# Feed-forwards that stream x plainly into an accumulator written in runs, and out-projections that restore the token order

## What was changed

`multiply` takes the two walks, of the streamed operand and of the accumulator, from a function of the block k. In feed-forwards 0, 1 and 2, from tile 2 on, x is streamed plainly and the accumulator is written with `rows_from_passes`, in runs of 4 floats that are 64 bytes apart, so that the tokens lie permuted in the bank and then in mid. Blocks 0 and 1 of mid keep the order of the tokens. In the out-projections of these feed-forwards the blocks from 2 on are put back in order: for odd output blocks mid is read with `rows_from_passes` (runs 64 bytes apart) and the accumulator written plainly; for even ones mid is read plainly and the accumulator written with `passes_from_rows`, in runs of 4 floats that are 272 bytes apart. Blocks 0 and 1 are still walked with `by_rows` on both sides. Nothing else changes.

```diff
--- before.py
+++ after.py
@@ -1304,20 +1304,40 @@
             def by_rows(ap):
                 return ap.rearrange("p (i j e) -> p j i e", e=4, j=4)
 
-            def multiply(ps, n, source, cols, k0=0, k1=KU, first=True, last=True, ready=None, before_last=None, middles=()):
+            def plain(ap):
+                return ap
+
+            def rows_from_passes(ap):
+                return ap.rearrange("p (i j e) -> p j i e", e=4, j=4)
+
+            def passes_from_rows(ap):
+                return ap.rearrange("p (j i e) -> p i j e", e=4, j=4)
+
+            def multiply(ps, n, source, cols, k0=0, k1=KU, first=True, last=True, ready=None, before_last=None, middles=(),
+                         order_of=None):
 
                 hi, lo = source
-                walk = by_rows if ps.shape[-1] == T else lambda ap: ap
-                into = walk(ps)
+                if order_of is None:
+                    usual = (by_rows, by_rows) if ps.shape[-1] == T else (plain, plain)
+
+                    def order_of(k):
+                        return usual
+
+                def streamed(part, k):
+                    return order_of(k)[0](part[:, k, cols])
+
+                def into(k):
+                    return order_of(k)[1](ps)
+
                 if ready is None and before_last is None and not middles:
                     pe.wait_ge(hi_split, n + 1)
                     for k in range(k0, k1):
-                        nc.tensor.matmul(into, block_of(w_hi, n, k - k0), walk(hi[:, k, cols]), start=first and k == k0, stop=False)
+                        nc.tensor.matmul(into(k), block_of(w_hi, n, k - k0), streamed(hi, k), start=first and k == k0, stop=False)
                     pe.wait_ge(lo_split, n + 1)
                     for k in range(k0, k1):
-                        nc.tensor.matmul(into, block_of(w_lo, n, k - k0), walk(hi[:, k, cols]), start=False, stop=False)
+                        nc.tensor.matmul(into(k), block_of(w_lo, n, k - k0), streamed(hi, k), start=False, stop=False)
                     for k in range(k0, k1):
-                        mm = nc.tensor.matmul(into, block_of(w_hi, n, k - k0), walk(lo[:, k, cols]), start=False,
+                        mm = nc.tensor.matmul(into(k), block_of(w_hi, n, k - k0), streamed(lo, k), start=False,
                                               stop=last and k == k1 - 1)
                     mm.then_inc(unit_used, 1)
                     return
@@ -1331,9 +1351,9 @@
                         if k == at:
                             extra()
                     w_h, w_l = block_of(w_hi, n, k - k0), block_of(w_lo, n, k - k0)
-                    nc.tensor.matmul(into, w_h, walk(hi[:, k, cols]), start=first and k == k0, stop=False)
-                    nc.tensor.matmul(into, w_h, walk(lo[:, k, cols]), start=False, stop=False)
-                    mm = nc.tensor.matmul(into, w_l, walk(hi[:, k, cols]), start=False, stop=last and k == k1 - 1)
+                    nc.tensor.matmul(into(k), w_h, streamed(hi, k), start=first and k == k0, stop=False)
+                    nc.tensor.matmul(into(k), w_h, streamed(lo, k), start=False, stop=False)
+                    mm = nc.tensor.matmul(into(k), w_l, streamed(hi, k), start=False, stop=last and k == k1 - 1)
                 mm.then_inc(unit_used, 1)
 
             def mean_total(q, n_tok):
@@ -1389,6 +1409,15 @@
                     nc.tensor.matmul(bank[4][:, 0:n_tok], minus128[:], z0_hi[:, cols], start=True,
                                      stop=True).then_inc(shift_meaned, 1)
 
+                def back_in_order(mo):
+                    def order_of(k):
+                        if k < FOLD // 2:
+                            return by_rows, by_rows
+                        if mo % 2:
+                            return rows_from_passes, plain
+                        return plain, passes_from_rows
+                    return order_of
+
                 def chunk(mo):
                     ps = bank[6 + mo % 2][:, 0:n_tok]
 
@@ -1403,7 +1432,8 @@
                         if mo == 1 and parts == 3 and u == 1:
                             mean_of_first()
                         multiply(ps, n0 + parts * mo + u, source, src_cols, k0, k1, u == 0, u == parts - 1,
-                                 ready if mo == 0 else None, shift_sum if mo >= 1 and parts == 1 else None)
+                                 ready if mo == 0 else None, shift_sum if mo >= 1 and parts == 1 else None,
+                                 order_of=None if parts == 1 else back_in_order(mo))
 
                 for mo in range(KD):
                     chunk(mo)
@@ -1411,6 +1441,9 @@
             def ffn(f, n0, n_tok, q):
 
                 in_hi, in_lo, cols = x_of(n_tok)
+
+                def permuted(k):
+                    return plain, rows_from_passes
 
                 def tile(t, ready=None):
                     g = KF * f + t
@@ -1418,7 +1451,7 @@
                         pe.wait_ge(mid_ready, g - PAIRS + 1)
                     for half in range(2):
                         multiply(bank[2 * (t % PAIRS) + half][:, 0:n_tok], n0 + 2 * t + half, (in_hi, in_lo), cols,
-                                 ready=ready if half == 0 else None)
+                                 ready=ready if half == 0 else None, order_of=permuted if f < 3 and t >= FOLD // 2 else None)
 
                 if q is None:
                     first_multiply(n0)
```

## The computation

```python
def swiglu_ffn(h, w_in, w_out):
    gate, up = jnp.split(h @ w_in, 2, axis=-1)
    return (jax.nn.silu(gate) * up) @ w_out

def reference(x, meta_tokens, ...):
    h = jnp.concatenate([meta, x], axis=1)
    for i in range(DEPTH):
        h = layer_norm(DEEPNORM_ALPHA * h + 0.5 * swiglu_ffn(h, ffn_w_in[i, 0], ffn_w_out[i, 0]), ...)
        mix = ...
        h = layer_norm(DEEPNORM_ALPHA * h + mix, ...)
        h = layer_norm(DEEPNORM_ALPHA * h + 0.5 * swiglu_ffn(h, ffn_w_in[i, 1], ffn_w_out[i, 1]), ...)
    return h[:, N_META:]
```

## The kernel as it stood

| | before |
|---|---|
| median of three runs | 1007.84 us (1007.71 to 1008.21) |
| profiled execution, its own time | 1007.63 us |
| span of the profiled execution | 1005.8 us |
| TensorE busy | 993.8 us (99%), 7932 matmuls |
| TensorE weight loads | 977.8 us (97%) |
| VectorE busy | 721.1 us (72%) |
| ScalarE busy | 510.8 us (51%) |
| GpSimd busy | 122.6 us (12%) |
| share of TensorE in the chain that ended last | 90% |
| granted TensorE clock, mean | 0.998 |

### Profiler output for the unedited kernel

The page is one execution under the profiler, slowest core; times in us unless marked ns, Lnnn a source line. Parts: engine busy times, 40 slices in busy tenths (PEclk is TensorE's granted clock), DMA queues, the critical chain, the costliest instruction groups (busy, mean ns, idle before and its releaser), DMA issues.

```text
span 1005.8 us, 19130 instructions
## 1 busy us (share of the span) xinstructions
PE 993.8 (99%) x7932; PEld 977.8 (97%) x7932; DVE 721.1 (72%) x1077; ACT 510.8 (51%) x743; POOL 122.6 (12%) x136
## 2 busy tenths in 40 slices
PE   8999999999999999999999999999999999999997
PEld 7999999999999999999999999999989999999986
DVE  5855657689899866557697565667897998866543
ACT  5643445465456543445565444445867766544340
POOL 2000002320002000003220000134152420000000
PEclk9999999999999999999999999999999999999999
DMA  9966656637762866556639665555355747866531
GB/s 249 263 194 181 176 159 179 192 93 209 232 177 81 242 199 181 168 164 183 198 89 259 179 185 156 172 168 161 85 148 145 201 116 234 254 196 197 184 132 42
DMA packets 324264, 176.60 MB, mean 176 GB/s; under 512 B 6658, under 2 KB 320048, under 8 KB 324176
## 3 DMA queue, kind: packets, MB, share of 16 engines
q1 hardware_dynamic: 323664, 174.15, 59.6%
q0 software_dynamic: 480, 1.15, 0.4%
q10 hardware_dynamic: 32, 0.07, 0.0%
HBM read 174.29 MB, written 1.05 MB: 174 GB/s over the span
## 4 chain that ended last, share of the span: by engine, by line
PE 90%; DVE 4%; DMA 1%; ACT 1%; issue 1%; POOL 1%; SPq 0%; POOLq 0%; DVEq 0%; ACTq 0%
PE bank L1318 23%; PE bank L1315 23%; PE bank L1320 23%; PE bank L1334 3%; PE bank L1335 3%; PE bank L1336 3%; PE bank L1475 2%; PE bank L1476 2%; PE bank L1474 2%; PE bank L1359 2%; PE bank L1360 2%; PE bank L1361 2%; DVE weights_lo L823 1%; DMA raw_weights<-in_ffn_w_in_dram 1%; DVE rms L1223 1%
## 5 line engine op out<-in xcount | busy, mean ns | idle before, releaser
L464 ACT ACTIVATE weights_hi<-raw_weights 128x1024 fp32r<-128x1024 f32 x335 | 353.7, 1059 | 403.9 <-PE bank L1320 286.5
L823 DVE TENSOR_TENSOR weights_lo<-raw_weights,weights_hi 128x1024 fp32r<-128x1024 f32 x334 | 417.0, 1255 | 196.0 <-ACT weights_hi L464 194.8
L1315 PE MATMUL bank<-x_hi,weights_hi 128*128 128x272 f32 (+1 forms) x1584 | 225.7, 285 | 0.5 <-ACT consts L628 0.5
L1318 PE MATMUL bank<-x_hi,weights_lo 128*128 128x272 f32 (+1 forms) x1584 | 224.0, 283 | 0.0
L1320 PE MATMUL bank<-x_lo,weights_hi 128*128 128x272 f32 (+1 forms) x1584 | 223.0, 282 | 0.0
L1315 PEld LDWEIGHTS bank<-x_hi,weights_hi 128*128 128x128 f32 x1584 | 206.0, 189 | 1.1 <-ACT consts L628 0.7
L1318 PEld LDWEIGHTS bank<-x_hi,weights_lo 128*128 128x128 f32 x1584 | 204.8, 188 | 0.0
L1320 PEld LDWEIGHTS bank<-x_lo,weights_hi 128*128 128x128 f32 x1584 | 204.2, 187 | 0.0
L1320 PE MATMUL bank<-mid_lo,weights_hi 128*128 128x272 f32 x462 | 67.2, 285 | 0.0
L1318 PE MATMUL bank<-mid_hi,weights_lo 128*128 128x272 f32 x462 | 66.8, 284 | 0.0
L1315 PE MATMUL bank<-mid_hi,weights_hi 128*128 128x272 f32 x462 | 66.7, 284 | 0.0
(11 more groups left out here) (230 smaller groups left out, 1208.6 us busy)
## 6 DMA issues: line engine op xcount, KB each, us to landing
raw_weights<-in_ffn_w_in_dram SPq DMA_DIRECT2D x176, 512.0 KB, 4.6
raw_weights<-in_ffn_w_out_dram SPq DMA_DIRECT2D x70, 512.0 KB, 3.6
raw_weights<-in_conv_w_in_dram SPq DMA_DIRECT2D x24, 512.0 KB, 3.9
raw_weights<-in_gla_w_in_dram SPq DMA_DIRECT2D x24, 512.0 KB, 3.9
raw_weights<-in_ffn_w_out_dram SPq DMA_DIRECT2D x24, 384.0 KB, 3.2
raw_weights<-in_conv_w_out_dram SPq DMA_DIRECT2D x8, 512.0 KB, 4.9
raw_weights<-in_gla_w_out_dram SPq DMA_DIRECT2D x8, 512.0 KB, 5.0
x_tok<-in_x_dram SPq DMA_DIRECT2D x2, 512.0 KB, 4.9
```

The costliest lines, as they stand in the source:

```text
L464: nc.scalar.activation(w_hi[:, n % RING, :], raw[:, n % RAW, :], ACT.Copy).then_inc(hi_split, 1)
L823: nc.vector.tensor_tensor(w_lo[:, s, :], raw[:, n % RAW, :], w_hi[:, s, :].bitcast(F32), ALU.subtract).then_inc(lo_split, 1)
L1315: nc.tensor.matmul(into, block_of(w_hi, n, k - k0), walk(hi[:, k, cols]), start=first and k == k0, stop=False)
L1318: nc.tensor.matmul(into, block_of(w_lo, n, k - k0), walk(hi[:, k, cols]), start=False, stop=False)
```

## A guess before measuring

TensorE was taken to bound the kernel wherever the change acts. From 1007.8 us, 2.9 us came off for x and nothing for mid, giving 1004.9, rounded to 1005.0 us, range 998 to 1014.5.

## On the chip

The kernel now needs 0.6% more time.

The changed kernel takes 1014.12 us, median of four runs (1012.68 to 1015.64); the kernel before, run beside it, 1007.78 us (1007.44 to 1008.21). The ratio is 1.006, 95% interval 1.0047 to 1.0073: slower by 6.3 us or 0.6%, where 1005.0 us and a gain had been forecast.

What follows compares the result with a forecast made beforehand.

Steps and rivals of the forecast that it cites:

- What bounds: Tiles and feed-forwards, wherever the change acts: TensorE busy 100.00 of 100.00 us, so only the pace of a matmul moves the end.
- Runs in the accumulator cost nothing: Accumulator writes: runs 64 bytes apart cost nothing by their count; a 512-column matmul in runs starts 9.5 ns over its columns.
- The term of x: Tiles, 2880 matmuls of x: reading plainly saves 1.0 ns each, a third of 3.1 ns, thus 2.9 us.
- The term of mid: Out-projections, 1440 matmuls of mid: no gain or cost, since each of the two ways keeps one side plain.
- The strongest way to the other side: Plain read of 272 is itself slow: 2880 matmuls go from 122.7 to about 125 ns, 6.6 us more, 1014.4 us; slower 0.36.

## Afterwards

### Why the prediction was wrong

The main cause of the 6.3 us: streaming 272 tokens plainly out of SBUF is slower in this layout than streaming them in runs of 4 floats 64 bytes apart. It costs 1.2 ns on each of the 2880 matmuls of x (124.2 against 123.0 ns, 3.3 us) and 3.2 ns on each of the 720 matmuls of mid that read plainly (2.3 us). The spans of the two profiled executions differ by 5.1 us and not by the sum, as the kernel before waited once for some 0.6 us near its start and the changed one did not. The order in which the accumulator is written has no effect in these groups. Eight matmuls, from start to start, in ns (hi by hi, hi by lo, lo by hi):

| | read in runs | read plainly |
|---|---|---|
| x, bank written in runs | 987, 989, 976 (before) | 993, 987, 1000 (changed) |
| x, bank written plainly | 986, 989, 981 (976 in the second and third feed-forward) | 993, 988, 1001 |
| mid, bank written in runs 64 bytes apart | 981, 983, 988 (before) | 1003, 1006, 1003 |
| mid, bank written plainly | 981, 983, 988 | 1003, 1006, 1003 |
| mid, bank written in runs 272 bytes apart | | 1000, 1001, 1004 (changed, even blocks) |

Going down a column changes next to nothing, going across changes up to 24 ns. The 981 comes from the first feed-forward of that run, where every second x_lo group took 1002 ns; what made it do so is open.

- **What bounds.** That TensorE alone bounds the changed stages and that only the pace of its matmuls can move the end was right: it was busy for 100 of 100 us from 320 to 420 us, with 808 matmuls in place of 815, and VectorE and ScalarE were busy for 0.3 and 0.2 us longer over the whole kernel.
- **Runs in the accumulator cost nothing.** Right, concluded from a 512-column matmul in runs that had the same excess over its columns as the 272-column one. With x read in runs and the bank written plainly, the tiles kept 815 matmuls in 100 us, exactly as with both in runs. The Trainium skill, page "Advanced Engine Details and Errata", section "Memory Cachelines", says of PSUM that any non-contiguous access pattern slows matmuls significantly. This case does not agree for runs of 4 floats: 984 ns for eight on average with the bank in runs and 984 with it plain. What it asks for best throughput, that every two consecutive elements be contiguous, is met by such runs.
- **The term of x, the step that failed.** The sum took 1.0 ns, a third of the difference between two excesses, off each of 2880 matmuls, 2.9 us, because a plain matmul of 256 columns stands 6.3 ns above its columns and one of 272 columns in runs 9.4. The two excesses were read from counts; from the starts they are 6.7 and 9.7 ns, which leaves their difference almost as it was. That difference was carried from one width and one layout to another. In the fourth feed-forward x lies in planes 1024 bytes apart; the changed tiles read planes 1152 and 1280 bytes apart. There the same order costs 1.2 ns more than the runs, not 1.0 less. The term had the wrong sign: +3.3 us. Whether it is the width or the layout that makes the plain read cheap at 256 columns, no run shows. The only plain matmuls of 272 columns before, in the first unit, stood at 126 ns and pointed the right way; they were set aside since they alternate between hi and lo. The kernel before has rows that bear on this. Both of these sequences alternate between hi and lo, the first reads and writes 272 columns in runs, the second 274 plainly:

```profile
299.85 0.28 PE L1335 MATMUL bank<-yc_lo,weights_hi 128*128 128x272 f32 x1
...
302.53 0.29 PE L1336 MATMUL bank<-yc_hi,weights_lo 128*128 128x272 f32 x1
303.14 0.29 PE L1359 MATMUL bank<-zg_hi,weights_hi 128*128 128x274 f32 x1
...
304.15 0.29 PE L1361 MATMUL bank<-zg_hi,weights_lo 128*128 128x274 f32 x1
```

The first go 121.8 ns apart (22 distances), the second 126.3 (eight), and two columns at 2.4 GHz are 0.8 ns of that. So alternating alone does not make a matmul slow, and plain reads stood higher here too, though the two read other tensors.
- **The term of mid, taken as nothing.** The reason given was that each of the two ways keeps one side plain. But a plain side is no merit, and the two ways are not alike. With mid read in runs everywhere the three out-projections took 194.9 us in place of 197.1, and 194.8 before; so the even output blocks, which read plainly, cost 2.2 to 2.3 us. The runs 272 bytes apart that they write are not the reason: plain reads with plain writes are as slow.
- **The strongest way to the other side.** It named the cause, the plain read of 272 itself, and its time, 1014.4 us, is close to the 1014.12 measured, but that closeness is partly luck, as the shares differ. It had 6.6 us from x alone at 125 ns a matmul. The traces show 3.3 us from x, 2.3 from mid, and 5.1 between the spans; what the median has beyond that lies in executions without a trace.

Why a plain read is slower is not settled. That its pace depends on more than the order is shown: with the planes of x_lo 1152 instead of 1280 bytes apart, the groups of x_hi, itself not moved, rose from 993 and 987 to 1000 ns and the kernel from the 51st matmul on by 2.7 us. Whether other accesses to the same memory, by the weight loads or other engines, have a part in it was not tested.

### What to carry to other kernels

When TensorE has no gap left, count matmuls in a full stretch and compare starts, because a change in how an operand is walked shows as 1 or 2 ns a matmul and nowhere else in the profile. Treat the order of the read and the order of the write as two separate variables, and try the square of the two before a third thing is built on one of them. An excess over the columns that is read off at one width and one layout is no price for another: here the nearest rows of the same or nearly the same width, though of another sequence of operands, had the right sign. Before a difference between two spans is shared out, look for a wait that only one of them has: 0.6 us near the start hid a tenth of this effect.

### What the runs showed that was not expected

- Reading 272 floats in 68 runs of 4 is faster than reading them in order, by up to 24 ns in eight matmuls (976 against 1000 for x_lo) in this layout, and it hardly matters whether the bank is written plainly, or in runs 64 or 272 bytes apart.
- Distances within a group depend on the plane: plain reads of x_hi against weights_lo alternate between 121 and 126 ns, those of x_lo go 120, 134, 125, 121, 124, 127, 124, 124. After the spacing of x_lo was changed, all three groups went 123.3, 123.0, 125.0, 128.7 and again, with a mean of 125.0.
- The same instructions can lock into another pattern: with x read in runs and the bank written plainly, the x_lo groups went 1002, 977, 1002, 977 ns through the first feed-forward and 976 in the next two.
- The same first 50 matmuls took 12.5 to 12.6 us in three executions and 16.5 us in three others. In one of the late ones the matmuls of the first unit start each 226 ns (14 distances, next fence), where the kernel before has 126. That is what 272 columns take at the lower clock level, 1.2 GHz (226.7 ns).

```profile
13.12 0.43 PE L1484 MATMUL bank<-x_lo,weights_hi 128*128 128x272 f32 x1
...
16.29 0.43 PE L1484 MATMUL bank<-x_lo,weights_hi 128*128 128x272 f32 x1
```

The profile's windows print a granted clock of 1.00 for these microseconds, but the clock records in the traces begin only later, at 17.5 us in the three late executions and at 5.5 to 7.0 us in the three early ones. So a printed 1.00 ahead of the first record says nothing, and the pace has to be read from the starts. Such 4 us are two thirds of what this study measures, so spans had to be compared from behind them.
